# Spreading the reciprocal softmax sums of two heads with one full-width matmul

**Profiler page.** How to read it: one execution, slowest core, us unless ns; L and a number is a source line. 1 busy time by engine, 2 the same in 40 slices (tenths; PEclk the granted TensorE clock), 3 DMA queues, 4 the chain that set the end, 5 groups by cost and what they waited for, 6 DMA issues and landing times.

```text
span 1665.9 us, 20686 instructions
## 1 busy us (share of the span) xinstructions
PE 1632.3 (98%) x8070; PEld 1312.5 (79%) x8070; DVE 794.0 (48%) x1315; ACT 660.7 (40%) x1192; POOL 76.3 (5%) x146
## 2 busy tenths in 40 slices
PE   6999999999999999999999999999999999999999
PEld 5887776667776578888888888888888888888887
DVE  5316533536786565523443255555434455555332
ACT  5315228556434562533432144434324344433221
POOL 3000211210002100000000000000000000000000
PEclk9999999999999999999999999999999999999999
DMA  5131000001103161000111233332222433332233
GB/s 154 51 52 39 26 14 26 26 14 60 43 26 114 64 252 51 26 1 1 51 45 38 64 100 90 101 99 79 82 95 89 126 102 118 97 102 95 89 98 111
DMA packets 166921, 121.31 MB, mean 73 GB/s; under 512 B 23448, under 2 KB 140456, under 8 KB 166824
## 3 DMA queue, kind: packets, MB, share of 16 engines
q1 hardware_dynamic: 165496, 115.53, 22.8%
q10 hardware_dynamic: 1328, 4.46, 0.7%
HBM read 115.77 MB, written 4.19 MB: 72 GB/s over the span
## 4 chain that ended last, share of the span: by engine, by line
PE 64%; DVE 1%; ACT 0%; issue 0%; DVEq 0%; ACTq 0%
PE tail_b L100 20%; PE tail_b L101 20%; PE tail_b L102 20%; PE tail_b L2411 2%; PE tail_b L2386 1%; PE tail_b L2375 0%; PE tail_b L2398 0%; PE tail_b L2322 0%; DVE tail_wl L2081 0%; PE tail_b L2530 0%; PE tail_b L2446 0%; PE tail_b L2459 0%; DVE tail_xs L2116 0%; DVE tail_pt L2150 0%; ACT tail_xs L1911 0%
## 5 line engine op out<-in xcount | busy, mean ns | idle before, releaser
L2239 DVE TENSOR_TENSOR ff_wl<-ff_wr,ff_wh 128x512 fp32r<-128x512 f32 (+1 forms) x176 | 168.4, 958 | 329.1 <-ACT ff_wh L2021 329.1
L2021 ACT ACTIVATE ff_wh<-ff_wr 128x512 fp32r<-128x512 f32 (+1 forms) x176 | 148.7, 846 | 378.0 <-PE tail_b L102 377.9
L100 PE MATMUL tail_b<-HH,ff_wh 128*128 128x512 f32 x704 | 273.9, 389 | 0.0
L101 PE MATMUL tail_b<-HL,ff_wh 128*128 128x512 f32 x704 | 273.9, 389 | 0.0
L102 PE MATMUL tail_b<-HH,ff_wl 128*128 128x512 f32 x704 | 273.9, 389 | 0.0
L100 PE MATMUL mix_gb<-HH,mix_wh 128*128 128x512 f32 x432 | 181.6, 420 | 0.8 <-ACT XR L529 0.7
L102 PE MATMUL mix_gb<-HH,mix_wl 128*128 128x512 f32 x432 | 169.2, 392 | 0.0
L101 PE MATMUL mix_gb<-HL,mix_wh 128*128 128x512 f32 x432 | 169.0, 391 | 0.0
L100 PE MATMUL tail_b<-tail_wh,HH 128*128 128x512 f32 x384 | 153.9, 401 | 3.1 <-DVEq L2079 1.9
L100 PEld LDWEIGHTS tail_b<-HH,ff_wh 128*128 128x128 f32 x704 | 132.2, 188 | 27.6
L102 PEld LDWEIGHTS tail_b<-HH,ff_wl 128*128 128x128 f32 x704 | 132.2, 188 | 27.5
(11 more groups left out here) (360 smaller groups left out, 2434.6 us busy)
## 6 DMA issues: line engine op xcount, KB each, us to landing
ff_wr<-in_ffn_w_up SPq DMA_DIRECT2D x88, 512.0 KB, 3.6
ff_wr<-in_ffn_w_down SPq DMA_DIRECT2D x88, 256.0 KB, 2.7
mix_wr<-in_w_in SPq DMA_DIRECT2D x26, 512.0 KB, 3.5
mix_wr<-in_xa_wkv SPq DMA_DIRECT2D x16, 512.0 KB, 3.5
XR<-in_x SPq DMA_DIRECT2D x8, 512.0 KB, 6.2
XR<-in_x ACTq DMA_DIRECT2D x1, 4096.0 KB, 19.2
tail_wr<-in_xa_wq SPq DMA_DIRECT2D x16, 256.0 KB, 5.4
tail_wr<-in_xa_wo SPq DMA_DIRECT2D x16, 256.0 KB, 3.4
```

What stands on the lines that cost most here:

```text
L100: pe.matmul(out, hi_w, hi_x, start=first, stop=False)
L101: pe.matmul(out, hi_w, lo_x, start=False, stop=False)
L2021: act.activation(part(FWH[m % FPART], m), part(FWR[m % FRAW], m), ACT.Copy).then_inc(w_hi, 1)
L2239: dve.tensor_tensor(part(FWL[m % FPART], m), part(FWR[m % FRAW], m), part(FWH[m % FPART], m), ALU.subtract)\
```

**Timings so far.**

- median of 3 runs: 1667.05 us (1666.35 to 1667.21)
- the profiled execution: 1667.61 us, span 1665.9 us
- TensorE matmul, busy: 1632.3 us (98%)
- TensorE weight load, busy: 1312.5 us (79%)
- VectorE, busy: 794.0 us (48%)
- ScalarE, busy: 660.7 us (40%)
- granted TensorE clock: 0.997 of full speed
- FoX spreading matmuls (line 1517): 64 records, from 289.4 to 397.3 us
- FoX reciprocals (line 1085): 16, of 152 to 166 ns

**Reference program.**

```python
for start in range(0, t, FOX_BLOCK):              # FOX_BLOCK = 128
    end = start + FOX_BLOCK
    logits = jnp.einsum('bqhd,bkhd->bhqk', q[:, start:end], k[:, :end]) * scale
    logits = logits + cum_log_f[:, :, start:end, None] - cum_log_f[:, :, None, :end]
    causal = pos[start:end, None] >= pos[None, :end]
    probs = jax.nn.softmax(jnp.where(causal, logits, MASK_VALUE), axis=-1)
    outs.append(jnp.einsum('bhqk,bkhd->bqhd', probs, v[:, :end]))
```

**Change tried.** The reciprocal is written for both heads at once, repeated over 64 columns each, into one of two buffers of 128 columns; one matmul with these 128 columns as weights spreads both heads over the 128 partitions. The identity stays the moving operand, and the waits and their places stay as they were.

```diff
-        RIN = sb("rin", [P, 32])
+        RIN = sb("rin", [P, 2, P])
...
             def inverse_sums(u):
                 dve.wait_ge(E("expd"), 2 * u + 2)
-                dve.reciprocal(RIN[:, 2 * u:2 * u + 2], SUM[:, 2 * u:2 * u + 2]).then_inc(E("rin"), 1)
+                dve.reciprocal(RIN[:, u % 2, :].rearrange("p (h d) -> p h d", h=2),
+                               SUM[:, 2 * u:2 * u + 2].unsqueeze(2).to_broadcast([P, 2, 64])).then_inc(E("rin"), 1)
...
                 pe.wait_ge(E("rin"), u + 1)
-                for hh in range(2):
-                    n = 2 * u + hh
-                    pe.matmul(M[5][64 * hh:64 * hh + 64, P:2 * P], RIN[:, n:n + 1].to_broadcast([P, 64]), ident,
-                              start=True, stop=True, skip_group_check=True)
+                pe.matmul(M[5][:, P:2 * P], RIN[:, u % 2, :], ident, start=True, stop=True, skip_group_check=True)
```

**Effect.** About level: a run takes 0.17% more time than it did.

The changed kernel took 1670.55 us, the median of 22 runs, against 1667.62 us before: a ratio of 1.0017, 95% interval 1.0011 to 1.0023. It is slower by some 2.9 us, 0.17%. The prediction had 1666.6 us with a range up to 1667.7.

What follows compares the result with a forecast made beforehand. The prediction took TensorE to bound the stretch: a full-width spread saves some 0.02 us in each of 16 bodies, 0.3 us in all, with the longer reciprocal off the path, giving 1666.6 us, range 1665.4 to 1667.7.

Steps and rivals of the forecast that it cites:

- TensorE sets the pace in this stretch.: In the 7 us stretch shown, TensorE is busy for all 7.00 us, VectorE for 2.59, so only TensorE's cost or waits count.
- Two half-width matmuls into the two halves of the array cost about one full-width one.: In each body's spread on TensorE: four half-width records hold it 0.27 us, two full-width ones 0.25 with the entry.
- The spread's entry cost is some 0.04 us whatever its shape, so a body saves 0.02.: At each spread on TensorE: 0.27 less 0.23 gives the entry; 0.21 plus entry makes 0.25, saving 0.02 us, 16 times.
- The sum, 1667.05 less 0.3: Whole kernel: the starting time of 1667.05 us less the 16 bodies' saving of 0.3 us, put down as 1666.6 us.
- The reciprocal grows to about 0.29 us and stays off the path.: On VectorE in each body: from 0.15 to some 0.29 us, 2.1 us in all, hidden by 0.61 us of waiting.
- The strongest way to a slower kernel is the longer reciprocal holding TensorE up, about 1669.2 us.: In every body, VectorE reads scores or outputs later and TensorE waits the full 2.1 us; no chance of its own given.

**Why the prediction was wrong.**

It forecast no change to speak of, 0.3 us faster, and the kernel became 2.9 us slower (ratio 1.0017, interval 1.0011 to 1.0023), which is outside the range given (1665.4 to 1667.7 us) though within 0.2% of the time before. The 1.7 us that the FoX part grew by are enough for that without the rest.

**The main cause is one more change of the weights' shape on TensorE in 8 of the 16 FoX bodies.** In those bodies the order before was projection (weights of 128 x 128), scores (64 x 128), spread and outputs (both 128 x 64), then transposes (128 x 128): three changes. A full-width spread between scores and outputs makes four. From the last projection matmul ahead of it to the next one behind it, such a body took 3.05 us before and 3.25 with the change; bodies without scores ahead of the spread have two changes in either kernel and moved by 0.02 us or less. Eight times 0.2 is 1.6 us, and the FoX stretch, all 16 bodies, grew by 1.7, from 110.25 to 111.93 us. The kernel before, the change and four variants show it:

| kernel | changes of shape in such a body | one such body, us | FoX stretch, us | median, us |
|---|---|---|---|---|
| before | 3 | 3.05 | 110.25 | 1667.35 |
| the change | 4 | 3.25 | 111.93 | 1670.55 |
| full-width spread, short reciprocal | 4 | 3.25 | 111.85 | 1669.99 |
| two half-width spreads, long reciprocal | 3 | 3.05 | 110.34 | 1667.56 |
| the change, spread moved ahead of the scores | 3 | 3.05 | 110.32 | 1667.54 |
| before, spread moved ahead of the scores | 4 | 3.20 | 111.51 | 1669.92 |

The Trainium skill says in "TensorEngine Tiling (Array Packing)", section Key Properties: "Changing tiling mode (not just tile) drains the TensorE". The traces agree: a matmul with weights of the shape ahead of it follows a projection matmul after 0.23 us, one with weights of 64 x 128 or 128 x 64 after 0.32 to 0.33, so one change costs about 0.1 us ahead of the next matmul. A body with four changes in place of three paid 0.15 to 0.2, for the matmuls behind a change are slower to get going too: the wide spread held TensorE 0.42 us right behind the scores and 0.31 with no change ahead of it, the outputs 1.02 us behind the wide spread and 0.98 behind the narrow one.

Point by point:

- *TensorE sets the pace in this stretch.* Right: it stayed busy for all 7.00 us of a stretch of 7 us in both kernels, and the 0.2 us of each of the 8 bodies came straight through to the end of the FoX part.
- *Two half-width matmuls into the two halves of the array cost about one full-width one.* Right for the streaming itself, where four narrow records (a half-width matmul is two) at 0.058 us and two wide ones at 0.105 make 0.23 and 0.21.
- *The spread's entry cost is some 0.04 us whatever its shape, so a body saves 0.02.* This is the step that failed. The 0.04 was read off half-width matmuls with other half-width ones behind them, and 0.105 off full-width ones in a row. What stands ahead and behind was left out: the wide spread holds TensorE 0.31 us behind full-width matmuls and 0.42 behind the scores, where 0.25 was put down, and the outputs behind it take 0.05 more. The body that was priced has the projection ahead of its spread and came out even, since its wide spread starts 0.09 us sooner; the 8 bodies that have scores there did not enter the sum. (The sum, 1667.05 less 0.3, also gives 1666.7 and not 1666.6, which changes nothing.)
- *The reciprocal grows to about 0.29 us and stays off the path.* The size was wrong: 128 elements a row took 0.94 us, over three times the estimate from a copy of as many. That it stays off the path was right: with the long reciprocal alone the kernel took 1667.56 us against 1667.35 (ratio 1.0003, interval 0.9994 to 1.0012), though VectorE works 12.6 us more (16 x 0.79).
- *The strongest way to a slower kernel is the longer reciprocal holding TensorE up, about 1669.2 us.* It got slower, but by another engine; with the long reciprocal alone the FoX stretch took 110.34 us against 110.25.
- *The granted clock* has no term in the prediction. The next paragraphs put 1.2 us on it.

**The rest, 1.2 of the 2.9 us, goes with the granted clock.** In the pair of profiles below this can be read off; for the medians it is argued from them, and why the clock falls where it does stays open. Soon after the FoX stretch TensorE waits 2.29 us for VectorE, in both kernels. TensorE's timeline behind that wait, before:

```profile
431.33 0.55 PE L1562 MATMUL mix_m<-ident,slots 128*128 128x128 f32 x3 [2.29 <-DVE slots L1141]
...
433.31 0.40 PE L100 MATMUL mix_gb<-HH,mix_wh 128*128 128x512 f32 x1
```

and after:

```profile
432.49 0.90 PE L1560 MATMUL mix_m<-ident,slots 128*128 128x128 f32 x3 [2.29 <-DVE slots L1142]
...
435.98 0.39 PE L100 MATMUL mix_gb<-HH,mix_wh 128*128 128x512 f32 x1
```

The same matmuls take 1.98 us from the end of the wait before (431.33 to 433.31) and 3.49 after. The busy time of the engines in the 20 us around it, before and then after, shows the granted clock (seventh figure, behind POOL) at 1.00 and at 0.91, that is part of the stretch at 1.2 GHz in place of 2.4:

```profile
425.00:445.00 20.00, 17.71 (x100) 14.46 (x99) 12.81 (x22) 8.12 (x11) 2.31 (x8) 1.00 0.10 27
```

```profile
425.00:445.00 20.00, 17.71 (x94) 14.56 (x93) 12.24 (x16) 9.34 (x12) 1.74 (x6) 0.91 0.10 27
```

Going along both traces, the changed kernel is 0.57 us ahead at 190 us (a projection matmul at 189.42 there and 189.99 before; both kernels have lost time to a low clock by then, at different places: the granted clock was 0.66 from 176 to 186 us before, 0.79 from 126 to 134 us after), 1.17 us behind once the last of the 8 longer bodies is done (388.14 against 386.97) and 2.67 behind at the matmul after the wait (435.98 against 433.31); the spans end 2.7 us apart. So in this pair 1.74 us come from FoX, 1.5 from the clock after the wait, and the clock ahead of FoX gave 0.57 back, which leaves 0.9 us to the clock. In the medians the three kernels with a longer FoX stretch lost 1.0 to 1.3 us more than the stretch grew (the change 2.9 for 1.7, the full-width spread alone 2.6 for 1.6, the moved half-width spread 2.6 for 1.3), the two with the old length 0.2 us. In the 20 us around the wait the profiles of all three kernels with a longer FoX stretch have a granted clock of 0.91; of the three with the old length, two have 1.00 and the one with the long reciprocal alone 0.91. So a later wait may lose the clock more often, but six profiles do not show it, nor how the chip chooses: 4 of 22 runs of the change had a mean clock of 0.998 or 0.999 and took 1666.6 to 1667.7 us.

**What to carry to other kernels.**

Price a matmul by its neighbours: where weights of 128 x 128, 64 x 128 and 128 x 64 alternate, count the changes of shape along TensorE's order, at 0.1 to 0.2 us each here, before counting matmuls. Two half-width matmuls into the two halves stream as fast as one full-width one, so putting them together saved nothing here. Where neighbours of equal shape can be put side by side, look for an order before a merge: moving the wide spread behind the full-width projection took the 0.2 us off each body again, though it only brought the kernel back to its old time (1667.54 us against 1667.35). On VectorE, a reciprocal is not to be priced as a copy: spread it out after it, not within it, if VectorE is short of time.

**What was unexpected of the hardware.**

- A float32 reciprocal of 128 elements a row took 0.94 us, one of 2 elements 0.15: 0.79 us for 126 elements, 6.3 ns each, against 0.29 us for a copy of 128 out of PSUM. The long one reads a source repeated over 64 columns; a multiplication of this kernel with a source repeated in the same way took 0.42 us for 256 elements, so the repeating is hardly the price.
- With the same 2.29 us wait ahead of them, the same matmuls took 1.98 us in one profile and 3.49 in another, by the granted clock (1.00 and 0.91 in the 20 us around it); and 22 runs of one kernel fell into three groups of some 1667, 1670.5 and 1674 us, with mean clocks of 0.998 or 0.999, 0.996 or 0.997, and 0.995.
